# Gate products of the RG-LRU in another order of outputs, with 64-wide corner blocks in longer chains

## The diff under test

The sequence of outputs becomes 0, 4, 1, 3 for the first gate, the same for the second, and then tile 2 of both. Within a stage all full products come first, and then the corners. Corners of 32 rows or columns are now taken as 64, the rest of which is zero in the block-diagonal tile. The waits of a stage stand at its start and its count goes up once, at its end; GpSimd waits for both gates of a group before it loads the next group's weights.

```diff
-        GATE_SEQ = [(0, 0), (0, 4), (0, 1), (0, 3), (0, 2), (1, 2), (1, 0), (1, 4), (1, 1), (1, 3)]
+        GATE_SEQ = [(m, j) for m in range(2) for j in (0, 4, 1, 3)] + [(0, 2), (1, 2)]
...
-                u = first
-                while u < first + count:
-                    m, j = GATE_SEQ[u]
-                    n = 1 if j == 2 else 2
+                low, up = (0, 64), (64, P)
+                for m in {GATE_SEQ[u][0] for u in range(first, first + count)}:
                     pe.wait_ge(bd_loaded[m], (g + 1) * (16 * BDP))
-                    if g * 2 * GT + u + n > 4:
-                        pe.wait_ge(gate_evac, g * 2 * GT + u + n - 4)
-                    for a in range(n):
-                        touch(u + a, GATE_SEQ[u + a][1], start=True)
-                    if j == 0:
-                        touch(u, 1, rows=(0, 32), stop=True)
-                        touch(u + 1, 3, rows=(96, P), stop=True).then_inc(gate_mm, 2)
-                    elif j == 1:
-                        touch(u, 0, cols=(0, 32))
-                        touch(u + 1, 4, cols=(96, P))
-                        touch(u, 2, rows=(0, 64), stop=True)
-                        touch(u + 1, 2, rows=(64, P), stop=True).then_inc(gate_mm, 2)
-                    else:
-                        touch(u, 1, cols=(0, 64), stop=True)
-                        touch(u, 3, cols=(64, P), stop=True).then_inc(gate_mm, 1)
-                    u += n
+                if g * 2 * GT + first + count > 4:
+                    pe.wait_ge(gate_evac, g * 2 * GT + first + count - 4)
+                for u in range(first, first + count):
+                    touch(u, GATE_SEQ[u][1], start=True)
+                if count == 4:
+                    touch(first + 2, 0, cols=low)
+                    touch(first + 3, 4, cols=up)
+                    touch(first, 1, rows=low, stop=True)
+                    touch(first + 1, 3, rows=up, stop=True)
+                    touch(first + 2, 2, rows=low, stop=True)
+                    touch(first + 3, 2, rows=up, stop=True).then_inc(gate_mm, 4)
+                else:
+                    touch(first, 1, cols=low, stop=True)
+                    touch(first, 3, cols=up, stop=True)
+                    touch(first + 1, 1, cols=low, stop=True)
+                    touch(first + 1, 3, cols=up, stop=True).then_inc(gate_mm, 2)
...
-                        pool.wait_ge(gate_mm, (2 * g - 1 + m) * GT)
+                        pool.wait_ge(gate_mm, 2 * g * GT)
```

## The program it belongs to

```python
xb = xc.reshape(B, L, N_RNN_BLOCKS, RNN_BLOCK)        # 16 blocks of 160 channels
r = sigmoid(einsum('blnc,ncd->blnd', xb, a_w).reshape(B, L, D_RNN) + a_b)
i = sigmoid(einsum('blnc,ncd->blnd', xb, x_w).reshape(B, L, D_RNN) + x_b)
log_a = -LRU_C * r * softplus(-lam)
a = exp(log_a)
u = sqrt(-expm1(2.0 * log_a)) * (i * xc)
```

## Baseline

| what | before |
| --- | --- |
| median of 3 runs | 1873.56 us |
| the profiled execution | 1874.17 us, span 1872.6 us |
| PE busy over the span | 1788.5 us (96%), 11547 instructions |
| ScalarE, VectorE busy | 1017.1 us (54%), 1198.6 us (64%) |
| gate matmuls (L730) | 208 records, first at 156.4 us, last at 388.7 us |
| gate stages in the chain that ended last | 4.34, 4.51 and 2.39 us in each of the four groups |
| share of L730 in that chain | 2.4% |
| mean granted clock of TensorE | 0.991 |

### Its profile

How to read it: one execution, slowest core, us unless ns; L and a number is a source line. 1 busy time by engine, 2 the same in 40 slices (tenths; PEclk the granted TensorE clock), 3 DMA queues, 4 the chain that set the end, 5 groups by cost and what they waited for, 6 DMA issues and landing times.

```text
span 1872.6 us, 27903 instructions
## 1 busy us (share of the span) xinstructions
PE 1788.5 (96%) x11547; PEld 1585.2 (85%) x11547; DVE 1198.6 (64%) x1392; ACT 1017.1 (54%) x1027; POOL 193.4 (10%) x201
## 2 busy tenths in 40 slices
PE   6999999999999999999999999999999999889894
PEld 6998998999999999999999999998567666666662
DVE  5764635637655555664344355454799999899994
ACT  5334645653443443454333433433689888888883
POOL 4001011000000000000000000000222132202140
PEclk9999999999999999999999999999999999999997
DMA  8555554555555555556566686557899999999983
GB/s 206 159 159 139 158 152 132 157 135 136 135 138 151 150 141 139 156 139 170 158 167 171 161 218 168 158 135 271 305 420 416 422 414 422 403 411 401 382 356 115
DMA packets 382044, 417.93 MB, mean 223 GB/s; under 512 B 15561, under 2 KB 362533, under 8 KB 366739
## 3 DMA queue, kind: packets, MB, share of 16 engines
q1 hardware_dynamic: 372505, 390.42, 63.5%
q0 software_dynamic: 7472, 17.78, 3.4%
q10 hardware_dynamic: 1968, 8.27, 1.3%
HBM read 406.67 MB, written 17.72 MB: 227 GB/s over the span
## 4 chain that ended last, share of the span: by engine, by line
PE 75%; DVE 9%; DMA 7%; issue 6%; ACT 3%; POOL 1%; SPq 0%; DVEq 0%; POOLq 0%; ACTq 0%
PE bank L672 17%; PE bank L674 17%; PE bank L673 17%; DVE w_low L1893 5%; DMA ring<-in_w_exp_down 4%; PE bank L730 2%; PE bank L851 2%; PE bank L852 2%; PE bank L853 2%; PE bank L1000 2%; PE bank L1002 2%; PE bank L1001 2%; ACT w_high L1314 1%; DMA ring<-in_w_exp_up 1%; DVE xs L1904 1%
## 5 line engine op out<-in xcount | busy, mean ns | idle before, releaser
L1474 DVE TENSOR_TENSOR low<-ring,high 128x2048 fp32r<-128x2048 f32 x172 | 394.2, 2292 | 534.3 <-ACT high L1086 533.9
L672 PE MATMUL bank<-x_high,high 128*128 128x288 f32 (+1 forms) x2160 | 649.9, 301 | 0.0
L674 PE MATMUL bank<-x_high,low 128*128 128x288 f32 (+1 forms) x2160 | 642.6, 298 | 0.0
L1086 ACT ACTIVATE high<-ring 128x2048 fp32r<-128x2048 f32 x172 | 329.4, 1915 | 517.4 <-DMA ring<-in_w_in 315.9
L673 PE MATMUL bank<-x_low,high 128*128 128x288 f32 (+1 forms) x1904 | 564.2, 296 | 0.0
L672 PEld LDWEIGHTS bank<-x_high,high 128*128 128x128 f32 x2160 | 406.3, 188 | 8.8 <-issue 7.7
L674 PEld LDWEIGHTS bank<-x_high,low 128*128 128x128 f32 x2160 | 405.8, 188 | 0.0
L673 PEld LDWEIGHTS bank<-x_low,high 128*128 128x128 f32 x1904 | 357.9, 188 | 0.4
L1893 DVE TENSOR_TENSOR w_low<-ring,w_high 128x2048 fp32r<-128x2048 f32 x128 | 287.3, 2285 | 15.3 <-ACT w_high L1314 14.9
L1314 ACT ACTIVATE w_high<-ring 128x2048 fp32r<-128x2048 f32 x128 | 242.1, 1922 | 35.0 <-DMA ring<-in_w_exp_up 19.8
L973 PE MATMUL bank<-w_high,xs 128*128 128x512 f32 x512 | 208.5, 407 | 21.1 <-DVE w_low L1893 14.4
(11 more groups left out here) (373 smaller groups left out, 2319.5 us busy)
## 6 DMA issues: line engine op xcount, KB each, us to landing
ring<-in_w_in SPq DMA_DIRECT2D x120, 1024.0 KB, 5.7
ring<-in_w_exp_up SPq DMA_DIRECT2D x32, 2048.0 KB, 20.3
ring<-in_w_exp_down SPq DMA_DIRECT2D x30, 2048.0 KB, 18.1
OG<-in_w_exp_gate SPq DMA_DIRECT2D x15, 2048.0 KB, 20.3
XG<-in_w_exp_gate SPq DMA_DIRECT2D x15, 2048.0 KB, 19.7
ring<-in_w_proj_rnn SPq DMA_DIRECT2D x20, 1024.0 KB, 5.9
ring<-in_w_proj_mlstm SPq DMA_DIRECT2D x16, 1024.0 KB, 6.0
ring<-in_w_out SPq DMA_DIRECT2D x16, 1024.0 KB, 5.9
```

Of the source, the lines that this page charges most:

```text
L672: pe.matmul(dst, hi[:, k, :], rhs_high(k), start=(k == 0), stop=False)
L674: last = pe.matmul(dst, lo[:, k, :], rhs_high(k), start=False, stop=(k == KD - 1))
L1086: act.activation(high[n % 4], raw[n % 4], ACT.Copy).then_inc(t_split, 1)
L1474: v.tensor_tensor(low[n % 4], raw[n % 4], high[n % 4].bitcast(F32), ALU.subtract).then_inc(t_rest, 1)
```

## Expected

TensorE was taken to bound the kernel at the gates. Six changes less at 0.2 us, 4.8 us in four groups, less some tenths lost later, gave 4.6 us less: 1869.0 us, range 1866.5 to 1872.5 us.

## On the chip

The edit hardly moved the run time (-0.24%).

The kernel with the change takes 1869.48 us, the median of 11 runs (1868.15 to 1871.25), against 1873.56 us before (11 runs, 1871.7 to 1875.68). The ratio is 0.9976, with a 95% interval of 0.9967 to 0.9984: 3.0 to 6.2 us faster, 4.5 us by the ratio and 4.1 us by the medians. The forecast was 1869.0 us, in a range of 1866.5 to 1872.5 us.

What follows compares the result with a forecast made beforehand.

Steps and rivals of the forecast that it cites:

- TensorE is the limit there: Where the gates are computed: TensorE is all busy, 24.80 us, so a stage's loss or gain shifts all that follows.
- a change of shape costs about 0.2 us net of its gap: Gate stages: the load waits 0.42 to 0.50 us, but matmuls drain meanwhile, leaving some 0.2 us fixed per change.
- the width of 32 or 64 hardly matters: Corner products of the gates: taking 64 rows or columns for 32 was said to make hardly any difference in time.
- six changes at 0.2 us: Gate stages: 14 changes of weight shape a group become 8, saving 1.2 us a group, 4.8 us in four.
- the halves of the array run side by side: Corner passes of the gates: four take two slots of 0.26 us, a chain of eight four slots, 1.2 us.
- ScalarE, with four sigmoids in one lot, would not hold up TensorE: Stage ends: banks are needed only one large product later, and next weight loads have tens of microseconds.
- The opposite case: After eight stages of four, ScalarE splits weights late; TensorE waits 0.8 us each, 6.4 us, ending at 1875.2 us; slower: 0.05.
- a saving in the stages is the whole of what moves: From the gates on: what a gate stage loses or gains should shift all that follows; 4.8 us in four groups.
- some tenths might be lost where other engines end the chain: Later in the kernel, where the chain passes through other engines: some tenths of a microsecond of the saving may go.

## Looking back

### Why the prediction was right, and where its sum was too large

The main cause of the outcome is shown: TensorE bounds the kernel while the gates are computed, and at every change of the weights' shape (full, rows or columns, and 32 against 64 rows) it stops loading ahead. Within one shape the load of a pass begins a slot of 0.26 us before its matmul, and a matmul starts every 0.26 us. At a change the load begins only 0.35 us after the start of the last pass (159.17 and 159.51 us in the first stage of the kernel before), and the next matmul starts with it. The net cost is 0.19 us a change on average. The change takes a group of gates from 14 such changes to 8. Four groups save 4 x 1.06 = 4.24 us by their stages, the chain of work that ended last shows 4.10 us of it behind the gates, it is still there 860 us later, where the router of the mixture of experts works, and the medians show 4.08 us (1873.56 to 1869.48 us). The Trainium skill, in "TensorEngine Tiling (Array Packing)", section "Key Properties", says that changing the tiling mode drains the TensorE, and changing only the tile does not. The traces agree: the gap before a load of another shape is 0.42 to 0.50 us, and inside a chain that passes from the lower to the upper half there is none.

- That TensorE is the limit there, and a saving moves everything behind it: right. PE is busy for 244.00 of the 244.00 us from 156 to 400 us, before and after, and what the stages lose arrives later on as well: with every corner as a full product the router came 10.1 us later than with the change, counted from the start of the gates.
- That a change of shape costs about 0.2 us net of its gap: right in kind, a little high in size. One change added and nothing else made a stage 0.19 to 0.20 us longer; with 32-wide corners put back, which adds the change from 32 to 64 rows, it was 0.17 us. By the starts of the matmuls a change into full or rows costs 0.20 us, one into 64 columns 0.14 and one into 32 columns 0.12.
- That the width of 32 or 64 hardly matters: right for the time, ratio 0.9999 with the width alone. But it isn't quite free: the wider corners cost 0.08 us a group, 0.3 us in four, which the sum left out.
- The term that was mis-sized is the one of six changes at 0.2 us, 1.2 us a group and 4.8 us in all. The stages gave 1.06 us a group and 4.24 us in all: of the six changes saved one was into columns, so they are worth 5 x 0.20 + 0.14 = 1.14 us, 0.19 us each, less 0.08 us for the width. The forecast of 4.6 us was 0.5 us above the 4.1 us measured, well inside the interval of the measurement. In part that is luck, as the forecast took some tenths off for a loss that did not occur.
- That the halves of the array run side by side, so that eight corner passes take four slots of 0.26 us: right. The chain of eight lasted 1.23 us with its change of shape, and 2.26 us when all of it was put in one half. The alternation in the program has no part in it: low, low, up, up gave the ratio 0.9977 to before where the change gave 0.9976.
- That ScalarE, with four sigmoids in one lot, would not hold up TensorE: right. The opposite case, 0.8 us in each of eight stages, did not occur. The product behind the first stage took 6.88 us against 6.87 before, and in no group did such a product become more than 0.01 us longer.
- That a saving in the stages is the whole of what moves: nearly. By the starts of the groups in the chain, the second, third and fourth gained 1.14, 1.11 and 1.09 us, all that their stages give, but the first 0.76 us. The seven large products between its last stage and the second group took 45.00 us after and 44.64 us before. These stretches have two lengths here, 0.36 us apart, in kernels with the same code there: before it was 44.64, 44.99 and 45.00 us in the three stretches, after 45.00 us in all, with one change of shape more 44.63 us in all. The difference is spread over the 336 matmuls, which follow each other at 132.3 or 133.4 ns on average; why is open. So the chain adds up: the stages, as its pieces, give 4 x 1.08 = 4.32 us, some 0.15 us came between the stages of a group, and 0.37 us went in these stretches, which leaves 4.10 us. That the chain and the medians agree to 0.02 us is therefore chance.
- That some tenths might be lost where other engines end the chain: none was lost up to the router (4.36 us ahead near 450 us, 4.35 us near 1313 us). Behind it the profiled executions differ by up to 2.6 us among themselves; why was not looked into.

It is also measured that leaving out changes isn't the aim in itself: with every corner as a full product, and no change of shape at all, the kernel took 1879.12 us, 0.28% more than before the change.

### What to carry to other kernels

Group small matmuls by the shape of their weights, and widen the narrow ones with zeros where that makes two shapes one: each change saved was worth 0.19 us here, where TensorE is the limit. Count the changes first, since this forecast came from a count in the code and the gaps in the loads; then check that the partial shape still pays, a pair of half-array passes saving one pass of 0.26 us. For a gain of a few microseconds compare landmarks in the chain of both kernels, as the last part of this one varied by more than half of the gain from run to run; and compare the stages themselves too, as stretches with the same code differed by 0.36 us.

### What the runs showed of the hardware

- Heights of 32 and 64 rows count as different shapes: the load behind such a change waited 0.42 us, and the stage grew by 0.17 us, with narrower columns in it that give back about 0.03 us.
- Two halves of the array run side by side without alternation in the program. With the order low, low, up, up the eight passes still started in four pairs, 0.01 us apart within a pair, and the chain took 1.25 us against 1.23. The Trainium skill, in "TensorE: Matmul & The Clock Gate", section "The mechanism", has matmuls start and end strictly in program order; two of one half in a row would then hold back the next half. If the two passes of a matmul stand together in the program, the chain would need seven slots of 0.26 us by that rule where it took four, 0.8 us more, and even low, up, low, up would need five. The measurement decides; how the chip comes to that overlap no run here shows, as the records don't say which half a pass is in.
- A float32 pass over 307 columns took 0.26 us in full and in half-array shape alike; with the upper rows' products left out and all eight passes in the lower half, they took 2.26 us with the change of shape.
